# A decoder layer on one core: a three-slot ring for the sample's gathers, the last projection's weights and embeddings moved forward, selection in halves, an output projection in two orders

## What was changed

- The sample's u rows use three slots (`US` = 3) instead of seven; slots 3 to 6 are free once the prompt's dots are done. Weight blocks 3 to 6 go there and wait for 256 dots (block 6 for the second transposes, as slot 6 is now `ynat[1]`).
- The embedding products stand before prompt rows 240 and 244, no longer among the sample rows, and ScalarE's copies with them; two GELUs move into the loop over the tiles.
- `V_AFTER` is new, and the last projection starts after three sample rows instead of nine. The gating of the first six tiles stands between the last dots, from dot 276 on.
- `top_head` is cut in two: `top_lists` (best 16 of both lists) and `top_pairs` (the rest), with four dots between; the waits for weights come two dots later, and so does one of a head's coefficients.
- The first turn of the output projection does the eight late blocks of four tiles first, then the eight GLA blocks, which wait for one `og_done` each; VectorE norms head by head.

```diff
+US = 3
-V_AFTER = (1, 2, 1, 2, 1, 3, 3, 3, 3, 2, 2, 0, 0, 0, 0, 0)
+V_AFTER = (1, 1, 2, 2, 2, 2, 3, 3, 4, 5, 4, 0, 0, 0, 0, 0)
-        ynat = [cnat[:, 0, :], cnat[:, 1, :]]
+        ynat = [cnat[:, 0, :], uring[UR - 1]]
-        wple = ([late0, late1, st[:, 0:D]] + [uring[(NU - UR + i) % UR] for i in range(UR)] +
+        wple = ([late0, late1, st[:, 0:D]] + uring[US:UR] + [uring[(TS - US + i) % US] for i in range(US)] +
+        u_slot = lambda j: j % UR if j < 2 * P else (j - 2 * P) % US
+        u_before = lambda j: j - UR if j < 2 * P else j - US if j >= 2 * P + US else 2 * P - 1 - (2 * P - 1 - u_slot(j)) % UR
...
                 if j == 1:
                     sp.wait_ge(emb_mm, NPLE + 1)
-                if 3 <= j < 3 + UR:
-                    sp.wait_ge(u_read, NU - UR + (j - 3) + 1)
+                if j == 3:
+                    sp.wait_ge(u_read, 2 * P)
+                if j == 3 + UR - US - 1:
+                    sp.wait_ge(yt_mm, 2)
+                if 3 + UR - US <= j < 3 + UR:
+                    sp.wait_ge(u_read, NU - US + (j - 3 - UR + US) + 1)
...
-                    pool.wait_ge(u_read, j - UR + 1)
+                    pool.wait_ge(u_read, u_before(j) + 1)
...
+                if turn_ == turns - 5:
+                    embedding_out(0, 8)
+                if turn_ == turns - 4:
+                    embedding_out(8, NPLE)
...
             for j in range(NPLE):
-                if j == 4:
+                if j == 2:
+                    gelu(turns - 2)
+                if j == 6:
                     gelu(turns - 1)
+                diagonals(done, done + V_AFTER[j])
+                done += V_AFTER[j]
                 act.wait_ge(tile_mm, j + 1)
...
-            pe.wait_ge(gs_out, 1)
-            pe.wait_ge(og_done, 8)
-            with pe.Fori(0, NOUT // SLOTS) as i:
+            def out_half(k, half):
+                for kt in range(8 * half, 8 * half + 8):
+                    if not half:
+                        pe.wait_ge(og_done, kt + 1)
+                    mm = pe.matmul(ps[:, k, 0:N], wring[:, k, kt * P:(kt + 1) * P], proj[:, OT + kt, :], start=(kt == 8), stop=(kt == 7))
+                if not half:
+                    mm.then_inc(w_slots_free, 1)
+            for k in range(SLOTS):
+                pe.wait_ge(w_in[k], (W_OUT + 1) * 16)
+                pe.wait_ge(banks_free, W_OUT * SLOTS + k + 1)
+                if k == 2:
+                    pe.wait_ge(gs_out, 1)
+                out_half(k, 1)
+            for k in range(SLOTS):
+                out_half(k, 0)
+            with pe.Fori(1, NOUT // SLOTS) as i:
...
-            prompt_rows(P + UNITS, 2 * P)
-            sample_residual()
-            sample_rows(2 * P, 2 * P + 4)
-            back(1)
-            sample_rows(2 * P + 4, 2 * P + 5)
+            prompt_rows(P + UNITS, 2 * P - 2 * UNITS)
             pe.wait_ge(ple_in, 16 * 5)
+            pe.wait_ge(yt_out, 1)
             embedding(0, 8)
-            sample_rows(2 * P + 5, 2 * P + 7)
+            prompt_rows(2 * P - 2 * UNITS, 2 * P - UNITS - 4)
             embedding(8, NPLE)
             sample_embedding()
-            sample_rows(2 * P + 7, 2 * P + 9)
+            prompt_rows(2 * P - UNITS - 4, 2 * P)
+            sample_residual()
+            sample_rows(2 * P, 2 * P + 1)
+            back(1)
+            sample_rows(2 * P + 1, 2 * P + 3)
...
+            for h in range(GH):
+                dve.wait_ge(og_rt, h + 1)
+                own(dve.reciprocal(ek[:, h, :], ek[:, h, :]))
...
             for i in range(heads):
                 j0 = i * PK
-                dots(j0, j0 + 4)
+                more, rest = i + 1 < heads, 1 <= i <= PH
+                dots(j0, j0 + 2)
+                if more:
+                    top_lists(i + 1)
+                dots(j0 + 2, j0 + 6)
+                if more:
+                    top_pairs(i + 1)
                 if i:
                     coefficients(2 * i - 1)
-                if i + 1 < heads:
-                    top_head(i + 1)
                 weights_of(i)
-                dots(j0 + 4, j0 + 12)
+                dots(j0 + 6, j0 + 10)
+                if rest:
+                    top_lists(heads + i - 1)
                 coefficients(2 * i)
-                    top_head(heads + i - 1)
+                dots(j0 + 10, j0 + 14)
+                if rest:
+                    top_pairs(heads + i - 1)
                 if 2 <= i <= PH + 1:
                     weights_of(heads + i - 2)
...
-                dots(j0 + 12, j0 + 16)
+                dots(j0 + 14, j0 + 16)
...
             add_back(1)
-            dots(2 * P + 20, 2 * P + 28)
+            for j in range(3):
+                dots(2 * P + 20 + 2 * j, 2 * P + 22 + 2 * j)
+                gated(j)
+            dots(2 * P + 26, 2 * P + 28)
             coefficients(2 * heads + 2)
-            dots(2 * P + 28, NU)
-            for j in range(3):
-                gated(j)
+            gated(3)
+            dots(2 * P + 28, 2 * P + 30)
+            gated(4)
+            dots(2 * P + 30, NU)
+            gated(5)
```

More of the change, by code:

```diff
@@ L698, in _ @@
                     exponentials(heads + turn_ // 2 - 2)
+                if turn_ == turns - 5:
+                    embedding_out(0, 8)
+                if turn_ == turns - 4:
+                    embedding_out(8, NPLE)
+                    act.wait_ge(emb_mm, NPLE + 1)
+                    act.activation(embs, ps[:, 1 + NPLE % 3, :], ACT.Copy).then_inc(emb_out, 1)
                 if turn_:
                     gelu(turn_)
-            diagonals(2 * P, 2 * P + 4)
+            diagonals(2 * P, 2 * P + 2)
             natural_out(1)
-            diagonals(2 * P + 4, 2 * P + 8)
-            embedding_out(0, 8)
-            diagonals(2 * P + 8, 2 * P + 10)
-            embedding_out(8, NPLE)
-            act.wait_ge(emb_mm, NPLE + 1)
-            act.activation(embs, ps[:, 1 + NPLE % 3, :], ACT.Copy).then_inc(emb_out, 1)
-            diagonals(2 * P + 10, 2 * P + 12)
-            gelu(turns - 2)
-            done = 2 * P + 12
+            diagonals(2 * P + 2, 2 * P + 3)
+            done = 2 * P + 3
             for j in range(NPLE):
-                if j == 4:
+                if j == 2:
+                    gelu(turns - 2)
+                if j == 6:
                     gelu(turns - 1)
+                diagonals(done, done + V_AFTER[j])
+                done += V_AFTER[j]
                 act.wait_ge(tile_mm, j + 1)
@@ L720, in _ @@
                     square(j - 1)
-                diagonals(done, min(done + V_AFTER[j], NU))
-                done += V_AFTER[j]
                 if j == 11:
@@ L1403, in _ @@
                 dve.tensor_tensor(o_[:, T:N], o_[:, T:N], b_[:, T:N], ALU.add).then_inc(og_out, 1)
-            dve.wait_ge(og_rt, GH)
-            own(dve.reciprocal(ek, ek))
-            for j in range(8):
-                ins = dve.scalar_tensor_tensor(out=proj[:, OT + j, :], in0=proj[:, OT + j, :], scalar=ggla[:, j % 2:j % 2 + 1],
-                                               in1=ek[:, j // 2, :], op0=ALU.mult, op1=ALU.mult)
-            own(ins)
-            dve.wait_ge(silu_done, 1)
-            for j in range(8):
-                dve.tensor_tensor(proj[:, OT + j, :], proj[:, OT + j, :], proj[:, RG + j, :], ALU.mult).then_inc(og_done, 1)
+            dve.wait_ge(silu_done, 1)
+            for h in range(GH):
+                dve.wait_ge(og_rt, h + 1)
+                own(dve.reciprocal(ek[:, h, :], ek[:, h, :]))
+                for j in (2 * h, 2 * h + 1):
+                    ins = dve.scalar_tensor_tensor(out=proj[:, OT + j, :], in0=proj[:, OT + j, :], scalar=ggla[:, j % 2:j % 2 + 1],
+                                                   in1=ek[:, h, :], op0=ALU.mult, op1=ALU.mult)
+                own(ins)
+                for j in (2 * h, 2 * h + 1):
+                    dve.tensor_tensor(proj[:, OT + j, :], proj[:, OT + j, :], proj[:, RG + j, :], ALU.mult).then_inc(og_done, 1)
             for j in range(16):
@@ L1449, in top16, with top_lists @@
                         then_plain(dve)
-            def top_head(head):
+            def top_lists(head):
                 scores = scores01[:, head % PH, head // PH] if head < heads else scores2[:, :, head - heads]
-                column = head * PK
                 own(dve.tensor_copy(two, scores))
@@ L1456, in top_head, with top_pairs @@
                 top16([two[:, s] for s in range(2)], [half[:, s] for s in range(2)], [halfi[:, s] for s in range(2)])
-                dve.tensor_copy(halff, halfi)
+                own(dve.tensor_copy(halff, halfi))
+            def top_pairs(head):
+                column = head * PK
                 own(dve.tensor_tensor(cand.rearrange("p (i j) -> p i j", j=16),
@@ L1491, in dots @@
                 for j in range(a, b):
-                    dve.wait_ge(u_in[j % UR], (j // UR + 1) * 16)
+                    dve.wait_ge(u_in[u_slot(j)], u_turn(j) * 16)
                     if j:
                         dve.wait_ge(u_read, j)
```

(17 more changed lines are left out.)

17 lines of the change are left out of this document (9 added, 8 removed).

## The program it belongs to

```python
a = rmsnorm(x, g_mix)
qg, kg, vg, rg, zg, qm, km, vm = split(a @ w_in)
o_g = rmsnorm(gla(qg, kg, vg, zg), g_gla_out) * silu(rg)
o_m = block_sparse_attention(qm, km, vm)
h = x + concatenate([o_g, o_m]) @ w_out
c = rmsnorm(h, g_ffn)
s1, i1 = top_k(q1 @ keys1, 16); s2, i2 = top_k(q2 @ keys2, 16)
top, pos = top_k(s1[:, None] + s2[None, :], 16)
experts = 128 * i1[pos // 16] + i2[pos % 16]
h = h + sum(softmax(top) * gelu(c . u[experts]) * v[experts])
h = h + sigmoid(h @ w_ple_gate) * (p @ w_ple_proj)
return rmsnorm(h, g_final), ...
```

## The kernel as it stood

| what | us |
|---|---|
| three runs, median | 2654.8 |
| three runs, lowest and highest | 2649.76, 2655.9 |
| the profiled execution | 2644.37 |
| its span in the trace | 2642.8 |

### Profiler output for the unedited kernel

One profiled execution on the slowest core, in us unless ns is written; L12 is line 12 of the kernel. 1 busy time (PEld: TensorE's weight loads), 2 busy tenths in 40 slices (PEclk: granted clock), 3 DMA queues, 4 the chain that ended last, 5 costly groups with the idle time before them and its releaser, 6 DMA issues.

```text
span 2642.8 us, 27962 instructions
## 1 busy us (share of the span) xinstructions
PE 2122.9 (80%) x9886; PEld 1222.3 (46%) x9886; DVE 1124.5 (43%) x2194; ACT 376.3 (14%) x788; POOL 851.4 (32%) x598
## 2 busy tenths in 40 slices
PE   8996899899798899777777777777777776776797
PEld 5775566555487676522222232223222222222566
DVE  2000001100175315785676766756655464443412
ACT  2000101001343001201111111111111101101111
POOL 0000000000000002664655655545655575553310
PEclk9998999999866899999999999998999999998998
DMA  4347989997411334999999999998999999999971
GB/s 160 141 156 281 362 345 368 357 363 265 181 71 42 134 132 190 421 417 405 410 409 410 402 406 407 402 409 365 410 413 420 416 417 419 412 422 421 404 305 69
DMA packets 139861, 854.83 MB, mean 323 GB/s; under 512 B 16385, under 2 KB 17218, under 8 KB 54258
## 3 DMA queue, kind: packets, MB, share of 16 engines
q0 software_dynamic: 85248, 612.41, 56.7%
q1 hardware_dynamic: 53938, 238.80, 23.5%
q10 hardware_dynamic: 576, 2.36, 0.2%
HBM read 844.07 MB, written 9.44 MB: 323 GB/s over the span
## 4 chain that ended last, share of the span: by engine, by line
PE 39%; DMA 27%; POOL 10%; issue 10%; DVE 7%; ACT 3%; SPq 3%; POOLq 0%; DVEq 0%; ACTq 0%
PE ps L759 12%; DMA aT<-in_vt,big 11%; DMA wring<-in_vt,big 10%; POOL big L476 6%; PE ps L852 6%; PE ps L1130 6%; PE ps L1155 4%; DMA big<-in_vt,big 3%; DVE big L1495 3%; POOL wring L484 2%; PE ps L868 2%; PE ps L805 2%; POOL aT L484 2%; DMA subk<-in_v 1%; ACT L638 1%
## 5 line engine op out<-in xcount | busy, mean ns | idle before, releaser
L1495 DVE CUSTOM_DVE_ANT_0 big<-big 128x2048 f32<-128x2048 f32 x288 | 660.3, 2293 | 203.1 <-DMA big<-in_u,big 173.7
L476 POOL DMA_INDIRECT big<-in_u,big x288 | 448.2, 1556 | 626.8 <-DVE big L1495 345.2
L1130 PE MATMUL ps<-aT,wring 128*128 128x512 f32 x816 | 383.0, 614 | 142.2 <-DMA aT<-in_vt,big 142.2
L1130 PE MATMUL ps<-wring 128*128 128x512 f32 x816 | 381.7, 612 | 125.8 <-DMA wring<-in_vt,big 125.8
L1130 PEld LDWEIGHTS ps<-aT,wring 128*128 128x128 f32 x816 | 150.4, 194 | 374.8 <-issue 241.9
L1130 PEld LDWEIGHTS ps<-wring 128*128 128x128 f32 x816 | 150.4, 193 | 355.4 <-issue 235.9
L1130 PE MATMUL ps<-big,wring 128*128 128x512 f32 x416 | 205.7, 641 | 88.0 <-DMA big<-in_vt,big 88.0
L446 POOL DMA_DIRECT2D big<-in_s x8 | 4.6, 571 | 726.4 <-PE ps L881 706.7
L671 ACT ACTIVATE wring<-ident,big 128x128 f32<-128x128 f32 x256 | 99.5, 398 | 924.8 <-PE ps L1130 924.8
L852 PE MATMUL ps<-aT,wring 128*128 128x288 f32 x768 | 202.3, 418 | 1.4 <-ACT big L545 1.4
L484 POOL DMA_INDIRECT wring<-in_vt,big x116 | 155.7, 1342 | 114.8 <-PE ps L1146 43.6
(11 more groups left out here) (303 smaller groups left out, 1988.9 us busy)
## 6 DMA issues: line engine op xcount, KB each, us to landing
big<-in_kT SPq DMA_DIRECT2D x128, 512.0 KB, 6.2
wring<-in_w_in SPq DMA_DIRECT2D x48, 1024.0 KB, 6.4
big<-in_v SPq DMA_DIRECT2D x48, 512.0 KB, 6.5
wring<-in_v SPq DMA_DIRECT2D x32, 512.0 KB, 5.4
states<-in_v SPq DMA_DIRECT2D x32, 512.0 KB, 5.8
wring<-in_w_out SPq DMA_DIRECT2D x16, 1024.0 KB, 4.8
big<-in_w_ple SPq DMA_DIRECT2D x9, 1024.0 KB, 26.5
subk<-in_v SPq DMA_DIRECT2D x16, 512.0 KB, 6.7
```

The costliest lines, as they stand in the source:

```text
L476: pool.indirect_dma_start(uring[j % UR], None, A["u"], bass.IndirectOffsetOnAxis(ap=eidx[:, j:j + 1], axis=0)).then_inc(u_in[j % UR], 16)
L1130: mm = pe.matmul(ps[:, 4 * t + c, :], diag[:, j % 4, :], vring2[j % VR][:, c * 512:(c + 1) * 512], start=(j % P == 0), stop=(j % P == P - ...
L1495: dve.tensor_tensor_reduce(prod, uring[j % UR], cnat[:, tile_of(j), :], 1.0, 0.0, ALU.mult, ALU.add, hid[:, j:j + 1]).then_inc(u_read, 1)
```

## Measured

New time over old: 0.9832, so faster.

The kernel after took 2607.8 us in the median (2605.0 to 2610.0, four runs), the kernel before 2652.3 us beside it (2647.9 to 2655.9): a ratio of 0.9832 [0.9812, 0.9852], 44.5 us faster. The profiled executions, on which the readings rest, have spans of 2642.8 and 2603.4 us.

The account below looks back on a forecast made before the run. Bound by the serial chain before the expert stage, its stream of 1 MB gathers (at best 421 GB/s), then TensorE in the last 208 us. 18 + 25 + 16 = 59 us off the median 2654.8 gave 2596 us, range 2575 to 2632.

Parts of the forecast that it names:

- A: Output projection in two orders: TensorE's 15.0 us pause and 3.2 us cold restart go, 18 us saved (bounds 12 and 18).
- B: Expert stage, selection in halves and waits two dots later: fuller gather queue, 25 us saved (bounds 9 and 35).
- C: The end: smaller sample ring, early weights and embeddings, gates between dots; 33.2 - 12.5 - 5 = 16 us saved.
- the argument on the queue's depth: Expert-stage gathers: two more u and v gathers queued on return, 10 us on top of 9.0, raise the rate toward 421 GB/s.
- Rival 1: Expert stage: slow gather issue beside dots is the limit, not queue depth; B is 9, 2612 us; chance 0.2.
- the doubt against B: Expert-stage gathers: transfers wait for descriptors while VectorE holds GpSimd's port, so B would be worth 9, not 25.
- the sum of the tail: Last prompt row to last sum: 174.7 us instead of 207.9, without v-row waits and embedding, plus 6.6; 33.2 less.
- new stalls: Behind the last prompt row: short stalls from the three-slot ring and the copy ahead of the transposes, charged 6.6 us.
- the early loads: Ahead of the last prompt row: five weight loads enter earlier and delay that row by 12.5 us.
- the dry stretch: At dot 260: VectorE's coefficients wait for a GELU behind embedding copies, gathers run dry once, 5 us lost.
- Rival 2: The end stays bound by transfers: early loads only take the gathers' place, C is 2, 2610 us; chance 0.15.
- Rival 3: Sample's three-slot ring closes a loop once v landings take about 29 us; 2674 us at 32.7; chance 0.06.

Follow-up runs that it names:

- A and B: Kernel after without the edits of C (ring of three slots, early weights, early embeddings, gates between the dots): 0.9813 of the kernel before, 2602.6 us.
- experiment 3: Kernel after with each dot over the first 1024 of 2048 columns: one run, no ratio; 421 instead of 420 GB/s, tail 188.0 us.
- five late loads: Kernel after with GELU first and dots first, plus loads of last-projection tiles 1 to 5 moved behind the last prompt row: 0.9777 of the kernel before.
- GELU first: Kernel after with ScalarE's GELU of turns 31 and 32 ahead of the embedding's copies in those turns: 0.9797 of the kernel before.
- dots first: Kernel after with dots 276 to 283 ahead of the first gate's products on VectorE, the remaining dots two gates earlier: 0.9801 of the kernel before.
- both edits of experiment 5: Kernel after with GELU first and dots first together: 0.9787 of the kernel before, tail 181.7 us.
- Experiment 6: Kernel after with GELU first and dots first, plus last-projection loads 3 to 5 or 1 to 5 moved behind the last prompt row: 0.9778 and 0.9777.
- ring of six: Kernel after with GELU first and dots first, the sample's ring with six slots instead of three, loads 3 to 9 following the sample's dots: 0.9762.
- loads 3 to 5 late: Kernel after with GELU first and dots first, plus loads of last-projection tiles 3 to 5 moved behind the last prompt row: 0.9778 of the kernel before.
- experiment 7: The run with the ring of six against GELU first and dots first with three slots: 0.9762 against 0.9787 of the kernel before.

## Review

### Why the prediction was right, and where it was wrong

The forecast of 2596 was 11.8 us too low; the range and the sign held. The range held with some luck: by the timed runs A and B together gave 49.6 us [46, 54] (0.9813) where 43 were forecast, which made up for part of the 16 that C did not give. By parts:

- **A, right.** 18 us forecast, 16.5 by the start of all executions, 24 [17, 30] by the timed runs. No pause, the granted clock at 1.00: both as written.
- **B, right in size, and half right in why.** 25 us forecast; 25.3 in the rows alone, 27.3 beside A (1418.6 to 1391.3). The rate came to 420 and the landings on return to 21 us, as the argument on the queue's depth wanted. Rival 1, the slow issue, fell by experiment 3. What I had wrong is that the splitting would be an afterthought: it brings two fifths.
- **The Trainium skill, SBUF — State Buffer, section "SBUF: two separate sides",** was the doubt against B. Its one half, that a DMA is not slowed by compute itself, agrees with 420 GB/s with whole and 421 with half dots. Its other half, descriptors held up by VectorE, agrees with the issues of 1611 against 1025 ns; that the transfers then run dry is not so here once the queue is deep (420 GB/s with landings of 21 us).
- **C, wrong: 16 us forecast, nothing measured.** The step that failed is the sum of the tail: 207.9 less 23.7 of waits less 16.1 of embedding plus 6.6 of new stalls, 174.7. The embedding did go, but instead of 6.6 us there were 24.3 (192.4 less 168.1): 21.5 of waits for v rows, and gates on a lower clock (120.2 us of TensorE for the sixteen instead of 115.1; the first took 8.17 where the granted clock was 0.74 over 2400 to 2420 us), less some 2 us elsewhere. The two terms against it, 12.5 for the early loads and 5 for the dry stretch, were right in sum: 17.6 us measured between "A and B" and the kernel after. One by one, five late loads shortened the rows by 12.8 us and GELU first by 2.9, while the stream, with the ring of three, stayed at 385 GB/s from 2240 to 2300 us.
- The waits of 23.7 us had been taken for something that an early first gate removes. The first of them were the stream, as the sample rows of the kernel before show:

```profile
2420.45 1.06 PE L1146 MATMUL ps<-wring 128*32 128x512 f32 x8 [0.28 <-DMA wring<-in_vt,big]
2425.66 1.94 PE L1146 MATMUL ps<-wring 128*32 128x512 f32 x8 [4.14 <-DMA wring<-in_vt,big]
2430.63 1.93 PE L1146 MATMUL ps<-aT,wring 128*32 128x512 f32 x8 [3.04 <-DMA aT<-in_vt,big]
2435.59 1.93 PE L1146 MATMUL ps<-aT,wring 128*32 128x512 f32 x8 [3.03 <-DMA aT<-in_vt,big]
```

They stand 5 us apart, a u and a v block of 2.49 us each, while TensorE needs 1.06 to 1.94. In the kernel after the first two also stand 5.0 us apart, and the third 7.4 behind the second; that is three blocks, and load 6 was issued in between, at 2399.77. The 8.9 us of waits ahead of the first gate are that. Of the other 12.6, waits of 3.05 us (at 2439.43) and 3.92 us (at 2472.48) go with dots first, and the rest stand ahead of the last sample rows: with both edits of experiment 5 the waits ahead of the first gate are still 8.6 us, the others 4.8.

- **Rival 2** (the end bound by transfers, C = 2, 2610 us) is nearest to what happened: the mark set for it, waits above 20 us, was met, and its time was 2 us off, with A and B at 43 us in it. Not all of it holds: the tail's stream was not full, but stopped twice with POOL, and dots first got 6 us of that back. It had 0.15; what I held against it, that the gathers "are queued early", does not hold where the stream is full: what one block gains the next loses. Experiment 6 shows that exchange directly.
- **Rival 3** was there in small: the loop of dot, gather, row and gate made the stop of 12.18 us once, not at three turns, because landings of v rows stayed below the 29 us that it needs (21.0 at most from 2395 to 2520 us). Its price was the 6 us of the tail that dots first gave back.
- Two sums of the prediction are off by 1 us: by its own terms C's bounds are 1 and 27, and rival 3 loses 77 at 32.7 us. Neither moves the forecast.

Left open: how much of the tail's dips in the ring of six is order and how much the loads that now come late. From 2460 to 2500 us the ring of three has 391 and 357 GB/s with both edits, 340 and 324 with loads 3 to 5 late and 359 and 318 with all five late, so the late loads go with a good part of it; nothing here separates the rest. The dip from 2240 to 2300 us is tied to the ring's size by experiment 7, in one execution, and by A and B with the ring of seven (421 GB/s there).

### What to carry to other kernels

Where one stream of transfers runs at its ceiling, a transfer moved forward is paid by the one that it displaces; count a gain only where the stream has a hole, or where the compute behind its last block gets shorter. Look for holes in windows of 20 us and ask of each which instruction stood in line ahead of the one that feeds the queue: a GELU behind copies, dots behind gates. A mean rate over a whole stage (417 from 1850 to 2300 us, 412 from 1040 to 2520 us here) hides them.

### What was not expected of the hardware

- Halving the dots (VectorE's busy time in 740 us went from 519 to 357) changed the transfer rate by 1 GB/s (420 to 421), and the issue of a gather from 1611 to 1025 ns.
- Two dots more in front of a wait, 4 MB more queued by the estimate, took 118 us of 314 from POOL's stops for dots over 1210 us.
- In the tail TensorE's granted clock fell behind short waits: three gates that followed waits of 6.35, 3.05 and 3.92 us for v rows took 8.17, 8.81 and 8.92 us instead of 7.17, with a mean granted clock of 0.74, 0.91 and 0.83 in their windows of 20 us.
